# Where the first tile's remaining expert slots are dealt with during the second tile

**Profile.** How to read it: one execution, slowest core, us unless ns; L and a number is a source line. 1 busy time by engine, 2 the same in 40 slices (tenths; PEclk the granted TensorE clock), 3 DMA queues, 4 the chain that set the end, 5 groups by cost and what they waited for, 6 DMA issues and landing times.

```text
span 982.7 us, 13727 instructions
## 1 busy us (share of the span) xinstructions
PE 713.2 (73%) x4153; PEld 354.9 (36%) x4153; DVE 691.2 (70%) x1734; ACT 400.3 (41%) x1150; POOL 618.2 (63%) x593
## 2 busy tenths in 40 slices
PE   7999987756977889877468766866585587675444
PEld 3567544412544546544113332322132244221100
DVE  3645939979687633999977698999964356677452
ACT  1262143334565752333324444644356344142322
POOL 0200776777777774576777767767776567667770
PEclk9999999978989989998679988788878789776555
DMA  9963999999999999999999999999999999999996
GB/s 355 289 246 111 343 408 413 412 410 408 411 410 408 404 410 404 360 387 372 355 386 391 407 407 407 407 403 406 409 403 407 413 409 421 410 409 410 405 410 270
DMA packets 122636, 375.96 MB, mean 383 GB/s; under 512 B 16251, under 2 KB 40915, under 8 KB 118724
## 3 DMA queue, kind: packets, MB, share of 16 engines
q0 software_dynamic: 83568, 303.44, 78.3%
q1 hardware_dynamic: 38660, 71.44, 19.8%
q10 hardware_dynamic: 336, 0.22, 0.1%
HBM read 372.86 MB, written 2.50 MB: 382 GB/s over the span
## 4 chain that ended last, share of the span: by engine, by line
DMA 28%; DVE 26%; PE 23%; POOL 10%; issue 6%; ACT 3%; SPq 3%; POOLq 0%; DVEq 0%
PE bank L485 14%; DMA rows<-in_peer_v,eid 13%; DMA rows<-in_peer_u,eid 7%; DVE rows L1625 6%; PE acc L485 6%; POOL rows L2228 4%; POOL rows L2246 3%; DMA more_u<-in_peer_u,eid 2%; SPq L2317 2%; DVE ql_t L1961 2%; DVE small L1960 2%; DMA z<-in_cache_kv 2%; PE bank L488 2%; DVE shared L1994 1%; DVE shared L2005 1%
## 5 line engine op out<-in xcount | busy, mean ns | idle before, releaser
L485 PE MATMUL acc<-rows,spread 128*64 128x512 f32 (+1 forms) x1124 | 328.4, 702 | 143.5 <-DMA rows<-in_peer_v,eid 100.9
L2228 POOL DMA_INDIRECT rows<-in_peer_v,eid x254 | 270.6, 1065 | 100.7 <-issue 68.9
L2246 POOL DMA_INDIRECT rows<-in_peer_u,eid x184 | 193.9, 1054 | 83.3 <-issue 47.6
L485 PEld LDWEIGHTS acc<-rows,spread 128*64 128x64 f32 (+1 forms) x1124 | 83.9, 155 | 315.1 <-issue 225.7
L1625 DVE CUSTOM_DVE_ANT_0 rows<-rows,xr_even 128x1024 f32<-128x1024 f32 x89 | 108.4, 1219 | 46.7 <-DMA rows<-in_peer_u,eid 45.8
L1625 DVE CUSTOM_DVE_ANT_0 rows<-rows,xr_odd 128x1024 f32<-128x1024 f32 x95 | 116.1, 1222 | 28.4 <-DMA rows<-in_peer_u,eid 27.7
L485 PE MATMUL acc<-more_v,spread 128*64 128x512 f32 (+1 forms) x140 | 70.9, 700 | 24.6 <-DMA rows<-in_peer_v,eid 17.3
L1231 ACT ACTIVATE spread<-wide_consts,wts 128x64 f32<-128x64 f32 (+1 forms) x288 | 83.7, 338 | 4.7
L2246 POOL DMA_INDIRECT first_u<-in_peer_u,eid x37 | 38.7, 1046 | 65.3 <-DVE eid L2047 42.6
L1222 ACT ACTIVATE gelus<-dots 128x2 f32<-128x2 f32 x144 | 28.7, 199 | 119.3 <-DVE dots L1625 118.6
L1224 ACT ACTIVATE wts<-gelus,gate 128x1 f32<-128x1 f32 x288 | 69.1, 287 | 4.7
(11 more groups left out here) (303 smaller groups left out, 1200.5 us busy)
## 6 DMA issues: line engine op xcount, KB each, us to landing
wring<-in_w_pq SPq DMA_DIRECT2D x8, 1024.0 KB, 9.9
wring<-in_cache_ckv SPq DMA_DIRECT2D x40, 128.0 KB
rows<-in_w_in SPq DMA_DIRECT2D x2, 2048.0 KB, 14.8
wring<-in_w_pq SPq DMA_DIRECT2D x2, 2048.0 KB, 12.1
wring<-in_w_out SPq DMA_DIRECT2D x4, 1024.0 KB, 10.3
z<-in_w_pq SPq DMA_DIRECT2D x4, 1024.0 KB, 8.1
wring<-in_cache_kv SPq DMA_DIRECT2D x32, 128.0 KB, 14.6
rows<-in_peer_v,eid POOLq DMA_INDIRECT x254, 13.3
```

Of the source, the lines that this page charges most:

```text
L485: return T.matmul(o, lhsT=l, rhs=r, start=start, stop=stop, skip_group_check=True)
L2228: nc.gpsimd.indirect_dma_start(out=v_ring[V_PLACE[n]], out_offset=None, in_=inp["peer_v"], in_offset=bass.IndirectOffsetOnAxis(ap=eid[t][: ...
L2246: nc.gpsimd.indirect_dma_start(out=u_ring[U_PLACE[n]], out_offset=None, in_=inp["peer_u"], in_offset=bass.IndirectOffsetOnAxis(ap=eid[t][: ...
```

**Starting point.**

| what | before |
|---|---|
| median of three runs | 985.53 us (984.76 to 986.1) |
| profiled execution, its own time | 984.96 us |
| its span in the trace | 982.7 us |
| VectorE busy | 691.2 us (70%) |
| TensorE busy | 713.2 us (73%) |
| from HBM, over the span | 382 GB/s |

**Task.**

```python
h = x + concat(mla(xn), dsa(xn)) @ w_out          # xn = rmsnorm(x)
q = (rmsnorm(h) @ w_pq).reshape(c, 8, 2, 128)     # 8 heads, two halves
s = einsum('chpd,hpkd->chpk', q, sub_keys)
sv, si = top_k(s, 16)
cand = sv[:, :, 0, :, None] + sv[:, :, 1, None, :]
cv, ci = top_k(cand, 16)                          # 16 of the 16,384 experts per head
gate = softmax(cv)
act = gelu(einsum('chkd,cd->chk', u_emb[eid], xc))
out = einsum('chk,chkd->cd', gate * act, v_emb[eid])
...
```

**Patch.**

`W_PQ`, the weight at each of the eight places per engine around the query product and choice of a tile, becomes 4 for the second tile and stays 2 for the sample tile. The second tile's total goes from 126 to 142; the sample tile's stays 161. The 84 slots are the same: each unit of weight is 84/142 = 0.59 slots instead of 84/126 = 0.67. All three engines follow the same weights; no operation, buffer or transfer is added or removed.

```diff
-W_IN, W_PQ, W_HEADS, W_PROMPT, W_INDEX, W_MID = 1, 2, 4, 5, 4, {"m": 4, "d": 2}
+W_IN, W_PQ, W_HEADS, W_PROMPT, W_INDEX, W_MID = 1, {1: 4, 2: 2}, 4, 5, 4, {"m": 4, "d": 2}
...
-FRONT = 5 * W_IN + 4 * W_HEADS + 8 * W_PQ + 16 * CHOOSE
+FRONT = 5 * W_IN + 4 * W_HEADS + 16 * CHOOSE
...
-SHARES = [18 * CHOOSE, FRONT + 12 + 9 * W_PROMPT, FRONT - 8 * CHOOSE + 3 * W_INDEX + 2 * STEPS * sum(W_MID.values())]
+SHARES = [18 * CHOOSE, FRONT + 8 * W_PQ[1] + 12 + 9 * W_PROMPT, FRONT + 8 * W_PQ[2] - 8 * CHOOSE + 3 * W_INDEX + 2 * STEPS * sum(W_MID.values())]
...
-                        share(W_PQ)
+                        share(W_PQ.get(t, 0))
```

**Forecast.** The prediction took gathers to bound the second tile's attention and VectorE its choice of experts. 7 us off the attention minus 4.6 us in the choice saved about 2.5 us, giving 983.0 us, between 977.5 and 988.5 us.

**Effect.** Change in run time: +0.37%.

The change made the kernel slower: 989.78 us (987.18 to 992.1, 9 runs) against 985.1 us before (983.79 to 987.94, 9 runs on the same chip), a ratio over the runs of 1.0037 with a 95% interval of 1.0022 to 1.0053. The profiled execution of the changed kernel took 992.1 us, span 989.9 us, and was the slowest of its nine; it was 1.2 us late already at the 46th dot product (238.9 against 237.7 us), before the two kernels' slots part, so durations of stages are compared here.

The account below looks back on a forecast made before the run.

Parts of the forecast that it names:

- The attention is held by the gathers: Second tile's attention: gathers set the pace; 3.8 fewer slots at 2.55 us are up to 9.7 us, 7 us taken.
- The extra slots cost the choice their 1.22 us on VectorE: Second tile's choice of experts: VectorE has no idle time, so 3.8 slots at 1.22 us each add 4.6 us.
- The transfers can feed the extra slots: Second tile's choice: transfers run some 50 GB/s below the attention's rate, so they can feed the added slots.
- The less the transfers are ahead at the end of the choice: After the choice: a smaller lead of the transfers makes the sample tile's start wait more; no size given.
- The strongest way to the other side: Attention and output product: TensorE's chain leaves only about 2 us; choice pays 4.6 us; about 988.5 us; slower by over 0.2%: 0.24.

**Why the prediction was wrong.**

**The main cause.** The second tile's choice of experts has room for about 30 slots without waiting for rows, and the kernel before had 30 there. Up to that number VectorE sets the pace and a slot costs it little more than its dot product: from 25 to 30 slots the choice grew from 87.4 to 93.1 us, 1.1 us a slot. The change put 34 slots there, and the rows of u and v could not be brought in fast enough for them. The choice with the restart behind it (the first 22 slots of the second tile's own experts) grew from 158.8 to 170.3 us, 11.6 us or 2.9 us a slot, and VectorE's waits for u rows in it grew from 3.6 to 10.6 us. Against the 11.6 us stand 5.5 us that came off ahead of the choice; the difference of 6.1 us in the traces is 4.7 us in the medians (989.78 against 985.1 us). With 30 of the v rows fetched as half rows in both kernels the loss was gone: 983.1 us with the change, 983.69 us without it. Where between 30 and 34 slots the limit lies was not tried.

**The attention is held by the gathers, and 3.8 fewer slots at 2.55 us, less what TensorE holds back, give about 7 us: the size was near, the reason only half right.** Four fewer dot products were done by the first scores, which begin the choice, and they came 5.5 us sooner. VectorE did wait 18.5 us less for u rows ahead of them (32.8 to 14.3 us), but its waits for TensorE and ScalarE grew by the same 18.5 us (25.2 to 43.7). What came off is what VectorE was less busy, 5.5 us; the waiting of 1.33 us a slot that the prediction counted on did not come back. The other way round it was paid: with five more slots ahead of the first scores they came 18.3 us later, with 14.0 us more of waiting for u rows, and the kernel took 993.88 us.

**The extra slots cost the choice their 1.22 us on VectorE, 4.6 us in all: the step that failed.** The number is right only as long as VectorE is the limit. The prediction read its marginal price from a stage in which VectorE was busy 24.2 of 25 us, and did not ask how near the second limit was. The choice and the restart lost 11.6 us, not 4.6. Of these, four dot products on VectorE make 4.9 us, and VectorE's longer waits for u rows 7.0 us (its other waits were 1.0 us shorter, and 0.7 us stays unassigned). The half rows took 6.3 us off the two stages of the change (170.3 to 164.0 us) and only 0.7 us off the same stages of the kernel before, and with them those waits were 3.1 and 1.4 us. So nearly all of what the dot products leave was the transfers'.

**The transfers can feed the extra slots, since they run some 50 GB/s below the attention's rate: wrong.** The prediction took the two lowest of four stretches, 349 and 358 GB/s; the other two had 386 and 376, and three of the four had a DMA share of 1.01 to 1.04, so that the engines were taken, where the attention's 409 GB/s stood beside 1.03. With four slots more the rates were 362, 397, 381 and 374 GB/s. That is 1.1 MB more over these 100 us, and four slots bring 4 x 1.05 = 4.2 MB of rows. The one clear gap before the change, a share of 0.90 at 349 GB/s from 400 to 425 us, is worth about (409 - 349) x 25 = 1.5 MB as an estimate. A gap in GB/s beside a full DMA share was hardly any room. The Trainium skill, page DMA: Bandwidth & Descriptors, section "Issuing engines are not separate DMA queues", says that transfers started by any engine end up on the same 16 DMA engines and interleave. The trace agrees: from 440 to 480 us of the kernel before, the gathers' queue took 89.8% of the 16 engines' time and the plain loads 12.5%. The packets there were small, 2.1 KB on average (pages of a cache among them) at 360 GB/s, against 3.8 KB at 406 GB/s from 300 to 350 us; whether that is why the rate is lower wasn't tried.

**The less the transfers are ahead at the end of the choice, the more the next stretch of slots waits at its start: right, but left out of the sum.** The restart lost 4.5 us. With the half rows in both kernels the change lost 0.9 us there (65.8 against 64.9 us).

**The strongest way to the other side had the wrong stage.** It let TensorE hold the attention, so that only 2 us come off, and the choice pay its 4.6 us, and so came to 988.5 us, near the measured time. That nearness is luck in the main: waits for TensorE and ScalarE did take over ahead of the choice, but 5.5 us came off, and it was the choice and the restart that paid more.

**It is not where the slots stand.** With six slots moved and spread evenly through the choice, without bunches at the query product, the kernel took 990.61 us. The bunches without any shift out of the attention took 984.03 us against 984.62. And with half rows the change kept its bunches and lost nothing.

**Nor is it that the attention leaves transfers unused.** That looked like the cause, since the rate there fell from 409 to 348 and 385 GB/s. But with slots held back in the attention and made up beside the output product, the kernel took 984.61 us against 984.62: transfers 1.5 MB behind by 380 us had caught up by 440 us, and the made-up slots fell into VectorE's wait for the first scores, which shrank from 8.7 to 1.4 us. The change was 2.8 MB behind by 400 us and still 1.6 MB by 480 us. Held-back work is lost when it is put where the second limit is already near.

What stays open is the share of each transfer (rows, weights, pages) in the choice's limit. The kernel with six slots moved stays open too: in its trace VectorE waited not for u rows but for TensorE's scores. So do the traces' 6.1 us against the medians' 4.7 us: each kernel was traced once, and the change in the slowest of its nine runs (992.1 us), so up to some 2 us of its stages may be that run's own.

**What to carry to other kernels.**

When work moves from a stage held by one resource to a stage held by another, price it in the second stage by both: by the busy engine as long as the other resource has room, and by that other resource beyond it. Count that room in bytes against the bytes that move, and look at the DMA share beside the rate; here an estimated 1.5 MB of room met 4.2 MB. On the side that gives work away, ask which engine's wait takes over when the first one shrinks; here 18.5 us less of waiting for rows became 18.5 us more of waiting for other engines. Then follow the lead that buffers hold into the stage behind, where the rest of the bill comes.

**What the runs showed that was not expected.**

- 7.9 MB fewer bytes, some 19 us of transfers at 409 GB/s, made the kernel before only 1 us faster (983.69 against 984.65 us), though its transfers ran near 409 GB/s over most of the span. In the choice VectorE set the pace (93.1 us with either), and the transfers there only fell to 263 to 329 GB/s between 400 and 500 us.
- After the change a DMA share of 1.03 and 1.04 stood beside 374 to 397 GB/s in the choice, before it 1.03 beside 409 in the attention: the share alone does not tell what the engines deliver.
- The best place lay between two losses: with 103 dot products done by the first scores the kernel lost 9.3 us, with 94 it lost 4.7 us, and between 98 and 101 no difference could be measured.
